# The first norm's factor behind the products: x turned as it lands, the factor applied to what comes out of PSUM

## The chip, the cores and the metric

The kernel runs on one core of one Trainium2 chip. Its time is the device time of one execution in microseconds (us), the median of three. The engines are named as the profile names them: PE is TensorE (PEld its weight loads), DVE VectorE, ACT ScalarE, POOL GpSimd and SP SyncE, which here only issues transfers. Each engine works through its own instructions in the order in which they were written, and engines wait for one another by semaphores.

## The reference, cut to what matters

Two layers over 256 tokens of 1024 features, in fp32. The change concerns the first norm and everything that the first projection feeds:

```python
hn = rms_norm(h, norm_mix_pre[l])        # x * rsqrt(mean(x*x) + eps) * g
p = hn @ w_in[l]                         # 1024 x 6912
p_rw, p_ret, g_rw, g_ret = _split(p, IN_SIZES)
y_rw = rwkv7_mixer(p_rw, rw_mu[l], ...)  # starts with p + (token_shift(p) - p) * mu
y_ret = retention_mixer(p_ret, positions)
merged = (jax.nn.sigmoid(g_rw) * (y_rw @ w_branch_rw[l])
          + jax.nn.sigmoid(g_ret) * (y_ret @ w_branch_ret[l]))
```

The factor rsqrt(mean(x*x) + eps) is one number for a token, and the weight g is one number for a feature. A product with w_in sums over features, so the factor of a token can be applied before it or behind it.

## The kernel before, in words

Each fp32 product is made of three fp32r products: x and every weight are split into a high part (`x_hi`, `w_hi`) and the rest (`x_lo`, `w_lo`), and TensorE adds hi\*hi, hi\*lo and lo\*hi in PSUM. The weights come as 1 MB units through a ring of four slots: SP loads unit u into `w_raw` when TensorE is done with unit u-4 (`unit_used`), ACT writes `w_hi` (L1394), DVE subtracts and writes `w_lo` (L1832). On ACT and DVE a call `ahead(u)` puts the splits up to unit u+2 into the engine's queue at that place, so the splits stand between the other work in a fixed order.

At the start SP loads x, the identity, the table of columns and unit 0. ACT squares x (L1427), GpSimd makes the factor, DVE scales x into `xn` (L1873), TensorE turns `xn` (L752), ACT writes `x_hi` times the norm's weight out of PSUM (L1493), DVE `x_lo` (L1879), and TensorE begins with unit 0 (L808, L813). Spare products of the identity (`keep_busy`, L709) stand ahead of the turns and behind them.

Units 0 to 6 ("rw") feed the RWKV mixer: ACT copies each unit's result out of PSUM into `psh` (L1511, L1514), and DVE mixes each token with the one before (L1970, L1972) into `pm`. The 22 units after them, counted from `FIRST["ret"]`, are 12 of retention, 8 of gates (12 to 19) and 2 of the RWKV branch (20 and 21). TensorE does them in quarters between the steps of the RWKV recurrence and the retention: `fill(step)` does as many quarters as the table `WEAVE` gives for a step, and `behind(step)` on ACT and DVE handles what is done by then. That table is the order of the whole section:

```python
"xa": 1, "xmv": 2, "s0": 2, "u1": 1, "s1": 3, "u2": 1, "s2": 1, "u3": 2, "y": 3,
"y2": 3, "yt": 4, "qk": 3, "sc0": 2, "o0": 3, "o1": 3, "stats": 6, "rest0": 0, "rest1": 2,
```

In `behind`, ACT takes the gates out of PSUM with a sigmoid (L1545) and then splits the next unit's high part. TensorE waits for that before it writes the same bank again: unit j of 16 to 19 waits for the gate j-4 (`gates_ev`), unit 20 for the gates 16 and 17, unit 21 for 18 and 19. On DVE `behind` is only the next unit's low part, and at the end the product with the gate. The recurrence has three rounds on DVE: an update (L2124), a state (L2132, L2134), then `behind`. Later come the norm of the heads (L2161 to L2172), `yrw_lo` (L2178), the scores times the decay (L2192), and the retention's norm, which ends in 16 products (L2219) for which TensorE waits before it turns the result (L1092).

## Time and profile before

| | |
|---|---|
| median of 3 runs | 1089.06 us (1088.99 to 1089.53) |
| profiled execution, its own time | 1088.86 us |
| its span | 1087.1 us |
| mean granted TensorE clock | 0.994 |
| PE busy | 1065.9 us, 98% |
| DVE busy | 735.0 us, 68% |
| ACT busy | 513.9 us, 47% |
| POOL busy | 197.9 us, 18% |
| bytes moved | 185.36 MB, mean 171 GB/s |
| w_lo on DVE (L1832) | 167 of 2361 ns |
| w_hi on ACT (L1394) | 166 of 1916 ns |

The span runs from the first to the last instruction of the profiled execution; its own time is 1.76 us longer. Busy shares are averages over the whole span, and a line's idle time is that of its engine just before it, with what ended it behind the arrow.

### The profile page before, as it was taken

Reading aid. Unit: us, or ns where it says so; the run is one execution under the profiler, and the core shown is the slowest. Engines: PE = TensorE matmul, PEld = TensorE weight load, DVE = VectorE, ACT = ScalarE, POOL = GpSimd, SP = SyncE. Lnnn points to the kernel's source line nnn. Section 1 sums busy time; section 2 is a strip of 40 time slices with the busy share of each in tenths; the row PEclk is TensorE's granted clock in tenths of the full one; section 3 lists DMA queues with packets and bytes.
Section 4 is the critical chain, followed back from the end, with each engine's and each line's share of the span. In section 5 each row is a group of like instructions: output and inputs, shape, how many; then the busy total and the mean of one; then the engine's idle time right before and its main releaser. Section 6 shows DMA issues by size and latency. Waiting matters only on the chain.

```text
span 1087.1 us, 19267 instructions
## 1 busy us (share of the span) xinstructions
PE 1065.9 (98%) x8012; PEld 943.6 (87%) x8012; DVE 735.0 (68%) x907; ACT 513.9 (47%) x602; POOL 197.9 (18%) x153
## 2 busy tenths in 40 slices
PE   7999999999999999999999999999999999999996
PEld 7978788999899999888888888889878898888885
DVE  6859555578678787547767644699856577675465
ACT  5373342554566555346434334644754544343353
POOL 2001262000002321000332400150400123322000
PEclk9989999999999999999999999999999999999998
DMA  8533323446465555555555555754433565555551
GB/s 282 192 117 117 118 80 118 120 165 230 156 207 170 184 193 183 193 166 193 182 179 184 189 194 180 257 162 156 159 117 102 178 223 187 183 186 191 194 193 39
DMA packets 125445, 185.36 MB, mean 171 GB/s; under 512 B 3200, under 2 KB 96944, under 8 KB 125376
## 3 DMA queue, kind: packets, MB, share of 16 engines
q1 hardware_dynamic: 123264, 177.60, 49.9%
q0 software_dynamic: 1968, 6.65, 1.9%
q8 instruction: 52, 0.85, 0.3%
q14 instruction: 17, 0.14, 0.0%
q10 hardware_dynamic: 144, 0.13, 0.0%
HBM read 183.31 MB, written 1.05 MB: 170 GB/s over the span
## 4 chain that ended last, share of the span: by engine, by line
PE 85%; DVE 7%; ACT 3%; DMA 2%; issue 2%; POOL 0%; SPq 0%; POOLq 0%; DVEq 0%; ACTq 0%
PE bank L637 26%; PE bank L624 21%; PE bank L597 20%; PE bank L689 4%; PE bank L767 3%; DVE w_lo L1832 2%; PE bank L912 2%; DVE xbc_f L2454 1%; PE bank L1362 1%; ACT w_hi L1394 1%; DMA w_raw<-in_w_out 1%; DMA w_raw<-in_ffn_w_up 1%; PE bank L716 1%; PE bank L1296 1%; PE bank L829 1%
## 5 line engine op out<-in xcount | busy, mean ns | idle before, releaser
L1832 DVE TENSOR_TENSOR w_lo<-w_raw,w_hi 128x2048 fp32r<-128x2048 f32 x167 | 392.8, 2361 | 187.5 <-ACT w_hi L1394 186.9
L1394 ACT ACTIVATE w_hi<-w_raw 128x2048 fp32r<-128x2048 f32 x166 | 316.4, 1916 | 149.4 <-DMA w_raw<-in_ffn_w_down 87.4
L597 PE MATMUL bank<-x_both,w_hi 128*128 128x256 f32 x1280 | 231.4, 283 | 0.2
L624 PE MATMUL bank<-x_both,w_hi 128*128 128x512 f32 x640 | 218.5, 394 | 0.0
L597 PEld LDWEIGHTS bank<-x_both,w_hi 128*128 128x128 f32 x1280 | 196.9, 189 | 1.8 <-issue 0.5
L597 PE MATMUL bank<-x_both,w_lo 128*128 128x256 f32 x640 | 180.3, 282 | 0.0
L624 PE MATMUL bank<-x_both,w_lo 128*128 128x256 f32 x640 | 166.1, 280 | 0.0
L624 PEld LDWEIGHTS bank<-x_both,w_hi 128*128 128x128 f32 x640 | 114.8, 188 | 20.5
L637 PE MATMUL bank<-w_hi,x_both 128*128 128x512 f32 x384 | 130.0, 406 | 0.1
L624 PEld LDWEIGHTS bank<-x_both,w_lo 128*128 128x128 f32 x640 | 120.5, 188 | 6.9
L597 PEld LDWEIGHTS bank<-x_both,w_lo 128*128 128x128 f32 x640 | 121.0, 189 | 0.0
L538 POOL CAST h_hi<-hid 128x512 f32 (+1 forms) x33 | 58.6, 1775 | 267.6 <-DVE hid L2341 135.1
L637 PEld LDWEIGHTS bank<-w_hi,x_both 128*128 128x128 f32 x384 | 73.2, 191 | 17.9 <-DVE w_lo L1832 0.5
L637 PE MATMUL bank<-w_hi,h_hi 128*128 128x512 f32 x216 | 84.9, 393 | 0.0
L637 PE MATMUL bank<-w_hi,h_lo 128*128 128x512 f32 x216 | 84.5, 391 | 0.0
L637 PE MATMUL bank<-w_lo,h_hi 128*128 128x512 f32 x216 | 83.8, 388 | 0.0
L637 PE MATMUL bank<-w_lo,x_both 128*128 128x512 f32 x192 | 76.4, 398 | 0.0
L481 POOL TENSOR_TENSOR norm_s<-norm_s 128x1 f32<-128x1 f32 x18 | 10.1, 560 | 282.1 <-DVE norm_s L1861 159.1
L1691 ACT ACTIVATE gate<-gate 128x512 f32<-128x512 f32 x20 | 12.6, 632 | 102.6 <-DVE gate L2335 102.6
L541 POOL TENSOR_TENSOR h_lo<-hid,h_hi 128x512 f32 (+1 forms) x33 | 51.3, 1553 | 4.7 <-POOL h_hi L538 3.9
L637 PEld LDWEIGHTS bank<-w_hi,h_lo 128*128 128x128 f32 x216 | 40.4, 187 | 9.5
L637 PEld LDWEIGHTS bank<-w_lo,h_hi 128*128 128x128 f32 x216 | 40.5, 188 | 8.9
(455 smaller groups left out, 1532.1 us busy)
## 6 DMA issues: line engine op xcount, KB each, us to landing
w_raw<-in_w_in SPq DMA_DIRECT2D x45, 1024.0 KB, 5.0
w_raw<-in_ffn_w_up SPq DMA_DIRECT2D x44, 1024.0 KB, 5.0
w_raw<-in_ffn_w_down SPq DMA_DIRECT2D x33, 1024.0 KB, 4.9
w_raw<-in_ffn_w_gate SPq DMA_DIRECT2D x22, 1024.0 KB, 5.1
w_raw<-in_w_out SPq DMA_DIRECT2D x12, 1024.0 KB, 4.9
w_raw<-in_w_branch_ret SPq DMA_DIRECT2D x4, 1024.0 KB, 5.1
w_raw<-in_ple_w_gate SPq DMA_DIRECT2D x4, 1024.0 KB, 5.0
w_raw<-in_w_branch_rw SPq DMA_DIRECT2D x2, 1024.0 KB, 5.8
```

Source lines behind the costliest of these rows:

```text
L538: pool.tensor_copy(h_hi[:, bass.ds(at(2 * j, it, 8), 2), :], hid[:, b, :].rearrange("p (i n) -> p i n", i=2)).then_inc(S(name + "_hhi"), 1)
L541: pool.tensor_tensor(h_lo[:, bass.ds(at(2 * j, it, 8), 2), :], hid[:, b, :].rearrange("p (i n) -> p i n", i=2), h_hi[:, bass.ds(at(2 * j, ...
L597: mm = pe.matmul(dst, w[:, w_slot, c0:c0 + P], x, start=(first and n == 0), stop=(last and n == 2))
L624: mm = pe.matmul(dst, w, x, start=(k == 0 and n == 0), stop=(k == KD - 1 and n == 1))
L637: mm = pe.matmul(pb[banks[m][c]][:, :], x[:, k0 + k, m * P:(m + 1) * P], w[:, u % RING, o:o + 512], start=(k0 + k == 0 and n == 0), stop=( ...
L689: mm = pe.matmul(pb[banks[m][c]][:, :], x[:, k_all, m * P:(m + 1) * P], w[:, (u + i) % RING, o:o + 512], start=False, stop=(i == 1 and k = ...
L716: tr = pe.transpose(pb[first_bank + 2 * m + k // 4][:, k % 4 * P:(k % 4 + 1) * P], xn[:, m, k * P:(k + 1) * P], ident)
L767: return pe.matmul(pb[4 + m][:, i * T:(i + 1) * T], x[:, k, m * P:(m + 1) * P], w[:, (u + i) % RING, k * T:(k + 1) * T], start=start, stop ...
L912: mm = pe.matmul(pb[first_bank + q][64 * dst:64 * dst + 64, o:o + 64], left(q, m, t, src), right(q, m, t, src), start=True, stop=True)
L1394: act.activation(w_hi[:, u % RING, :], w_raw[:, u % RING, :], ACT.Copy).then_inc(hi_split, 1)
L1691: act.activation(gate[:, j // 2 % 2, :], gate[:, j // 2 % 2, :], ACT.Silu).then_inc(S(name + "_gate"), 1)
L1832: dve.tensor_tensor(w_lo[:, u % RING, :], w_raw[:, u % RING, :], w_hi[:, u % RING, :], ALU.subtract).then_inc(lo_split, 1)
```

## The change

The identity is loaded first, then x, with the eight columns of the norm's weight between its halves; unit 0's weights come as two transfers, and the rest of the columns behind them. TensorE turns x itself as each half lands. `x_hi` and `x_lo` are made of the unscaled x. DVE splits the high part of unit 0 in two halves, and its low part is made half by DVE and half by GpSimd. Units 0 and 1 have their products with `w_lo` last. The factor, made meanwhile, is spread over the partitions by two products with the identity into bank 5 and copied to `x_scale`. DVE multiplies each "rw" unit by it out of PSUM (`to_scale`), ACT writes `(1 - mu)` times that, and DVE adds `mu` times the token before. The retention's blocks get the factor in ACT's copy, where a token is a partition. The gates are multiplied by DVE into `sig_rw` and `sig_ret` in `behind` (signal `gates_raw`), and ACT's sigmoid works on them in place. Unit j of 16 to 21 now waits for the same gates by `gates_raw`.

```diff
+            sp.dma_start(ident, kc[:, 0, :]).then_inc(S("ident_landed"), 16)
             for m in range(NHALF):
                 sp.dma_start(resid[:, m, :], x_d[m * P:(m + 1) * P, :]).then_inc(S(f"x_landed{m}"), 16)
-            sp.dma_start(ident, kc[:, 0, :]).then_inc(S("ident_landed"), 16)
-            sp.dma_start(cols[:, :], io["cols"]).then_inc(S("cols_landed"), 16)
+                if not m:
+                    sp.dma_start(cols[:, 0:8], io["cols"][:, 0:8]).then_inc(S("first_cols"), 16)
+            first_w = w_raw[:, 0, :].rearrange("p (k n) -> p k n", k=8)
+            sp.dma_start(first_w[:, 0:4, :], w_in_k[:, 0:4, 0:256]).then_inc(S("first_w"), 16)
+            sp.dma_start(first_w[:, 4:8, :], w_in_k[:, 4:8, 0:256]).then_inc(raw_landed[0], 16)
+            sp.dma_start(cols[:, 8:NCOL], io["cols"][:, 8:NCOL]).then_inc(S("cols_landed"), 16)
...
-            norm(0)
+            rsqrt(norm_s[:, 6:7], norm_s[:, 2:3], "norm_ms", 1, "norm_rt")
+            pool.wait_ge(S("first_hi"), 2)
+            pool.tensor_tensor(w_lo[:, 0, UNIT // 2:UNIT], w_raw[:, 0, UNIT // 2:UNIT], w_hi[:, 0, UNIT // 2:UNIT],
+                               ALU.subtract).then_inc(S("norm_xn"), 2)
+            rsqrt(norm_s[:, 7:8], norm_s[:, 3:4], "norm_ms", 2, "norm_rt")
...
-                            read("gates_ev", j - 15, j - 4)
+                            read("gates_raw", AGAIN["gates_raw"][1] + j - 15, j - 4)
                         elif j >= 20:
                             pe.wait_ge(S("rw_done"), 1)
-                            read("gates_ev", 6 + 2 * (j - 20), 17 + 2 * (j - 20))
+                            read("gates_raw", AGAIN["gates_raw"][1] + 6 + 2 * (j - 20), 17 + 2 * (j - 20))
...
+            turn_first()
+
+            for k in range(KD):
+                if k % 4 == 0:
+                    pe.wait_ge(S("first_hi"), k // 4 + 1)
+                pe.wait_ge(S("norm_hi"), k + 1)
+                for c in range(2):
+                    high_first(0, 4, c, k, x_hi, w_hi, start=(k == 0 and c == 0))
+                normed(0)(k)
+                for c in range(2):
+                    high_first(0, 4, c, k, x_lo, w_hi)
+            pe.wait_ge(S("norm_xn"), 4)
+            for k in range(KD):
+                if k == KD - 1:
+                    pe.wait_ge(S("norm_rt"), 2)
+                    for m in range(NHALF):
+                        pe.matmul(pb[5][:, m * P:(m + 1) * P], norm_s[:, 6 + m:7 + m].to_broadcast([P, P]), ident,
+                                  start=True, stop=True)
+                for c in range(2):
+                    mm = high_first(0, 4, c, k, x_hi, w_lo, stop=(k == KD - 1 and c == 1))
+            mm.then_inc(unit_used, 1)
...
+            def rw_kept(j, it):
+
+                act.wait_ge(S("rw_cp"), j + 1)
                 if j:
-                    act.activation(psh[:, j % 2, :, 1:T + 1], bank(j % 4, 2), ACT.Copy).then_inc(S("rw_cp"), 1)
-                else:
-                    for c in range(2):
-                        ins = act.activation(psh[:, 0, c, 1:T + 1], bank(3 * c, 2)[:, c, :], ACT.Copy)
-                    ins.then_inc(S("rw_cp"), 1)
-
-            in_step("rw", rw_copy)
+                    act.wait_ge(S("rw_pm"), 2 * j)
+                for i in range(2):
+                    ins = act.activation(act_w[:, i, :], psh[:, j % 2, i, 1:T + 1], ACT.Copy,
+                                         scale=keep[:, 2 * j + i:2 * j + i + 1])
+                ins.then_inc(S("rw_init"), 1)
...
+                        act.wait_ge(S("gates_raw"), AGAIN["gates_raw"][1] + j - 11)
+                        dst = (sig_rw if j < 16 else sig_ret)[:, 2 * (j % 4):2 * (j % 4) + 2, :]
+                        act.activation(dst, dst, ACT.Sigmoid).then_inc(S("gates_ev"), 1)
...
+            sum_squares(0, 0)
+            dve.wait_ge(S("first_cols"), 16)
+            first_lo(range(2))
+            dve.wait_ge(S("first_w"), 16)
+            first_w(0)
+            first_lo(range(2, 4))
+            dve.wait_ge(raw_landed[0], 16)
+            first_w(1)
+            dve.sem_inc(hi_split, 1)
+            first_lo(range(4, 8))
             dve.wait_ge(S("first_hi"), 1)
+            dve.tensor_tensor(w_lo[:, 0, 0:UNIT // 2], w_raw[:, 0, 0:UNIT // 2], w_hi[:, 0, 0:UNIT // 2],
+                              ALU.subtract).then_inc(S("norm_xn"), 2)
+            dve.sem_inc(lo_split, 1)
...
+            def to_scale(j):
+
+                dve.wait_ge(unit_used, FIRST["rw"] + j + 1)
+                if j >= 2:
+                    dve.wait_ge(S("rw_pm"), 2 * (j - 1))
+                dve.tensor_tensor(psh[:, j % 2, :, 1:T + 1], bank(j % 4 if j else 4, 2),
+                                  x_scale[:, :].unsqueeze(1).to_broadcast([P, 2, T]), ALU.mult).then_inc(S("rw_cp"), 1)
...
+            dve.wait_ge(unit_used, 1)
+            link(dve.tensor_copy(x_scale[:, :], pb[5][:, 0:T]))
+            for j in range(7):
+                to_scale(j)
+                ahead(FIRST["rw"] + j)
+                shift_mix(j)
...
+                while 12 + scaled_gates[0] < min(done, 20):
+                    j = 12 + scaled_gates[0]
+                    dve.wait_ge(unit_used, FIRST["ret"] + j + 1)
+                    if j == 16:
+                        dve.wait_ge(S("rw_done"), 1)
+                    dst = sig_rw if j < 16 else sig_ret
+                    dve.tensor_tensor(dst[:, 2 * (j % 4):2 * (j % 4) + 2, :], bank(4 + j % 4, 2),
+                                      x_scale[:, :].unsqueeze(1).to_broadcast([P, 2, T]),
+                                      ALU.mult).then_inc(S("gates_raw"), 1)
+                    scaled_gates[0] += 1
```

The first place is DVE's beginning. The names are x (`resid`), its turned parts (`x_both`) and the weights; the rows of before:

```order
L1861 SCALAR_TENSOR_TENSOR norm_s<-norm_s 128x1 [waits norm_ss]
L1873 TENSOR_SCALAR xn<-resid,norm_s 128x512 [waits norm_rt]
L1873 TENSOR_SCALAR xn<-resid,norm_s 128x512
L1861 SCALAR_TENSOR_TENSOR norm_s<-norm_s 128x1 [waits norm_ss]
L1873 TENSOR_SCALAR xn<-resid,norm_s 128x512 [waits norm_rt]
L1873 TENSOR_SCALAR xn<-resid,norm_s 128x512
L1890 CAST w_hi<-w_raw 128x2048 [waits raw_landed0]
L1879 SCALAR_TENSOR_TENSOR x_both<-bank,cols,x_both 128x256 [waits norm_hi,cols_landed]
L1879 SCALAR_TENSOR_TENSOR x_both<-bank,cols,x_both 128x256 [waits norm_hi] x7
```

and of the kernel changed:

```order
L1898 SCALAR_TENSOR_TENSOR norm_s<-norm_s 128x1 [waits norm_ss]
L1966 SCALAR_TENSOR_TENSOR x_both<-bank,cols,x_both 128x256 [waits norm_hi,ret_rc]
L1966 SCALAR_TENSOR_TENSOR x_both<-bank,cols,x_both 128x256 [waits norm_hi]
L1971 CAST w_hi<-w_raw 128x1024 [waits ret_qd]
L1966 SCALAR_TENSOR_TENSOR x_both<-bank,cols,x_both 128x256 [waits norm_hi] x2
L1971 CAST w_hi<-w_raw 128x1024 [waits raw_landed0]
L1966 SCALAR_TENSOR_TENSOR x_both<-bank,cols,x_both 128x256 [waits norm_hi] x4
L1984 TENSOR_TENSOR w_lo<-w_raw,w_hi 128x1024 [waits first_hi]
```

The two scalings and the one cast of before are gone; the eight `x_lo` now stand around two half casts, and half of `w_lo` follows them.

The second place is DVE in the rounds of the recurrence, from the state of the second round (`st`) on. Before:

```order
L2134 TENSOR_TENSOR st<-stmp,pc 128x256 [waits dve_step]
L1832 TENSOR_TENSOR w_lo<-w_raw,w_hi 128x2048 [waits hi_split,rw_st]
L2124 TENSOR_TENSOR a_rm<-a_rm,bank 64x256 [waits rw_up]
L2124 TENSOR_TENSOR a_rm<-a_rm,bank 64x256
L2132 TENSOR_TENSOR stmp<-bank,st 128x256 [waits rw_s]
L2134 TENSOR_TENSOR st<-stmp,pc 128x256 [waits dve_step]
L1832 TENSOR_TENSOR w_lo<-w_raw,w_hi 128x2048 [waits hi_split,rw_st]
```

Changed:

```order
L2207 TENSOR_TENSOR st<-stmp,pc 128x256 [waits dve_step]
L2071 TENSOR_TENSOR sig_rw<-bank,x_scale 128x512 [waits unit_used,rw_st]
L1869 TENSOR_TENSOR w_lo<-w_raw,w_hi 128x2048 [waits hi_split]
L2197 TENSOR_TENSOR a_rm<-a_rm,bank 64x256 [waits rw_up]
L2197 TENSOR_TENSOR a_rm<-a_rm,bank 64x256
L2205 TENSOR_TENSOR stmp<-bank,st 128x256 [waits rw_s]
L2207 TENSOR_TENSOR st<-stmp,pc 128x256 [waits dve_step]
L2071 TENSOR_TENSOR sig_rw<-bank,x_scale 128x512 [waits unit_used,rw_st]
L1869 TENSOR_TENSOR w_lo<-w_raw,w_hi 128x2048 [waits hi_split]
```

A multiplication by `x_scale` stands ahead of each `w_lo` whose `w_hi` ACT makes behind the same gate. ACT there, changed (before, the same rows read `sig_rw<-bank` and wait for `unit_used`):

```order
L1427 ACTIVATE w_hi<-w_raw 128x2048 [waits unit_used,raw_landed1]
L1583 ACT_TABLE_LOAD
L1583 ACTIVATE sig_rw<-sig_rw 128x512 [waits first_hi]
L1427 ACTIVATE w_hi<-w_raw 128x2048 [waits unit_used,raw_landed2]
L1583 ACTIVATE sig_rw<-sig_rw 128x512 [waits first_hi]
L1427 ACTIVATE w_hi<-w_raw 128x2048 [waits unit_used,raw_landed3]
```

Here `first_hi` is the semaphore that `gates_raw` shares. The sigmoid now waits for DVE's multiplication, and `w_hi` stands behind the sigmoid.

The third place is DVE between `yrw_lo` and the scores. Before:

```order
L2178 TENSOR_TENSOR yrw_lo<-ytmp,yrw_hi 128x1024 [waits rw_yhi]
L1832 TENSOR_TENSOR w_lo<-w_raw,w_hi 128x2048 [waits hi_split] x2
L2185 TENSOR_TENSOR qd_f<-resid,decay 128x512 [waits ret_small,ret_qf]
L2192 TENSOR_TENSOR sco<-bank,decay 128x512 [waits ret_s]
L2192 TENSOR_TENSOR sco<-bank,decay 128x512
```

Changed:

```order
L2251 TENSOR_TENSOR yrw_lo<-ytmp,yrw_hi 128x1024 [waits rw_yhi]
L2071 TENSOR_TENSOR sig_rw<-bank,x_scale 128x512 [waits unit_used]
L1869 TENSOR_TENSOR w_lo<-w_raw,w_hi 128x2048 [waits hi_split]
L2071 TENSOR_TENSOR sig_ret<-bank,x_scale 128x512 [waits rw_done,unit_used]
L1869 TENSOR_TENSOR w_lo<-w_raw,w_hi 128x2048 [waits hi_split]
L2258 TENSOR_TENSOR qd_f<-resid,decay 128x512 [waits ret_small,ret_qf]
L2265 TENSOR_TENSOR sco<-bank,decay 128x512 [waits ret_s]
L2265 TENSOR_TENSOR sco<-bank,decay 128x512
```

Two more multiplications stand between the two weight splits, and a third behind the first scores. At the end, DVE's last gate stands behind the 16 products (L2292 changed, L2219 before):

```order
L2292 SCALAR_TENSOR_TENSOR sg_rm<-bank,ret_s,sg_rm 128x128 [waits dve_step]
L2292 SCALAR_TENSOR_TENSOR sg_rm<-bank,ret_s,sg_rm 128x128 x15
L2071 TENSOR_TENSOR sig_ret<-bank,x_scale 128x512 [waits unit_used]
L1869 TENSOR_TENSOR w_lo<-w_raw,w_hi 128x2048 [waits hi_split]
L2298 TENSOR_TENSOR yret_lo<-bank,yret_hi 128x512 [waits ret_yhi] x4
```

## Rows read from the trace of the kernel before

**Rows 1.** TensorE's waits in the whole span: for what, us in total, times, longest.

```profile
PE bank L1076 <- DVE sco L2192: 0.9, 1, 0.9
...
PE bank L829 <- ACT act_w L1553: 0.4, 1, 0.4
```

**Rows 2.** Timeline 4 to 20: start, us, engine, line, operation, tiles, count, idle before.

```profile
4.46 0.63 ACT L1427 ACTIVATE xn<-resid 128x512 f32<-128x512 f32 x1 [2.44 <-DMA resid<-in_x]
...
6.03 2.50 PE L709 MATMUL bank<-consts 128*128 128x128 f32 x10 [6.03 <-DMA consts<-in_consts]
...
8.32 3.43 PE L752 MATMUL bank<-consts,xn 128*128 128x128 f32 x16
...
10.77 3.03 ACT L1493 ACTIVATE x_both<-bank,cols 128x256 fp32r<-128x256 f32 x8 [3.65 <-PE bank L752]
...
11.59 1.95 PE L709 MATMUL bank<-consts 128*128 128x128 f32 x16
...
11.72 3.23 DVE L1879 SCALAR_TENSOR_TENSOR x_both<-bank,cols,x_both 128x256 fp32r<-128x256 f32 x8 [0.30 <-ACT x_both L1493]
...
13.29 4.14 PE L808 MATMUL bank<-x_both,w_hi 128*128 128x256 f32 x32
...
19.24 1.92 ACT L1394 ACTIVATE w_hi<-w_raw 128x2048 fp32r<-128x2048 f32 x1 [3.64 <-DMA w_raw<-in_w_in]
```

**Rows 3.** Timeline 183 to 197, ScalarE and VectorE.

```profile
183.03 0.60 ACT L1545 ACTIVATE sig_rw<-bank 128x512 f32<-128x512 f32 x1 [3.66 <-PE bank L597]
...
183.52 1.91 ACT L1394 ACTIVATE w_hi<-w_raw 128x2048 fp32r<-128x2048 f32 x1
...
185.53 2.29 DVE L1832 TENSOR_TENSOR w_lo<-w_raw,w_hi 128x2048 fp32r<-128x2048 f32 x1 [0.49 <-ACT w_hi L1394]
...
189.25 0.74 DVE L2124 TENSOR_TENSOR a_rm<-a_rm,bank 64x256 f32<-64x256 f32 x2 [1.43 <-PE bank L993]
...
193.36 2.29 DVE L1832 TENSOR_TENSOR w_lo<-w_raw,w_hi 128x2048 fp32r<-128x2048 f32 x1 [0.49 <-ACT w_hi L1394]
...
195.69 0.77 DVE L2124 TENSOR_TENSOR a_rm<-a_rm,bank 64x256 f32<-64x256 f32 x2
```

**Rows 4.** Timeline 148 to 154, GpSimd.

```profile
149.89 2.66 POOL L519 TENSOR_TENSOR resid<-q_rm,trig 128x256 f32<-128x256 f32 x1
...
152.62 0.73 POOL L520 TENSOR_TENSOR q_rm<-resid 128x256 f32<-128x256 f32 x1
```

**Rows 5.** Timeline 212 to 229, rows of three engines.

```profile
218.33 1.23 DVE L2178 TENSOR_TENSOR yrw_lo<-ytmp,yrw_hi 128x1024 fp32r<-128x1024 f32 x1 [1.13 <-ACT yrw_hi L1616]
...
220.48 1.07 ACT L1622 ACTIVATE resid<-bank 128x512 f32<-128x512 f32 x2
...
222.09 1.16 PE L1054 MATMUL bank<-resid 64*128 64x128 f32 x16
...
226.33 0.68 DVE L2185 TENSOR_TENSOR qd_f<-resid,decay 128x512 f32<-128x512 f32 x1
...
226.94 1.27 DVE L2192 TENSOR_TENSOR sco<-bank,decay 128x512 f32<-128x512 f32 x2
```

**Rows 6.** The chain that ended last, in time: start, us, what.

```profile
189.21 1.62 PE bank L597 x12
...
194.19 3.05 PE bank L597 x24
...
238.82 13.01 PE bank L597 x108
```

**Rows 7.** Timeline 241 to 251, VectorE.

```profile
241.88 2.29 DVE L1832 TENSOR_TENSOR w_lo<-w_raw,w_hi 128x2048 fp32r<-128x2048 f32 x1
...
246.69 4.23 DVE L2219 SCALAR_TENSOR_TENSOR sg_rm<-bank,ret_s,sg_rm 128x128 f32<-128x128 f32 x16
```

**Rows 8.** Windows, TensorE: stretch, length, busy (count), granted clock, DMA, GB/s.

```profile
63.00:69.00 6.00, 6.00 (x19) 0.50 0.20 76
...
1080.00:1087.00 7.00, 0.00 (x0) 0.50 0.28 104
```

123 lines of the change are left out of this document (61 added, 62 removed).

## The prediction

> **What bounds the kernel now.** I read the page's busy times first, then TensorE's waits, then the timeline. TensorE is busy for 98% of the span. It is idle for some 21 us in all. The waits between its instructions are under a microsecond each; two of them lie in the part that the change touches, 0.9 for the retention scores and 0.4 ahead of the low-rank products [rows 1]. The rest is 6.03 before its first instruction [rows 2] and some 9 after its last. So TensorE is fed just in time nearly everywhere: whatever comes later for it by more than a small slack costs its full length, and nothing later gives it back. The question is therefore not how much work VectorE and ScalarE have (they are busy for 68% and 47%), but at which places a result that TensorE waits for moves behind something else in their queues.
>
> **The start: removed, moved, added.** Before, the identity lands at 6.03, TensorE turns x from 8.32, ScalarE writes x_hi from 10.77, and the first product starts at 13.29, its queue held by the eight spare matmuls until 13.54 [rows 2]. The factor of the norm no longer stands ahead of the turning. The identity is now the first transfer. It must land before 4.46, when half of x had landed after the same issue time [rows 2], and hardly before 2; I take 3.0. Then, with the durations of [rows 2]: five spare matmuls 2.5, to 5.5; 16 turns 3.4, to 8.9; eight spare ones 1.95, to 10.9. ScalarE's x_hi starts two turns into the second half, at 7.8, and ends at 10.8; VectorE's first pair of x_lo (0.4 each, from 3.23 for eight) and the first half of w_hi (0.6, half of the old cast) are done by about 10.2. So the first product is at 10.9. 32 products take 4.0, so it is 14.9 when the low part of unit 0's weights is wanted. VectorE has its half at 14.4 (x_hi seen at 8.8, eight x_lo 3.2, two casts 1.2, the subtraction 1.15, half of the 2.29 of [rows 3]). 16 low products 1.95 and the two short broadcast products 0.5 end unit 0 at 17.4 instead of 19.4: -2.0.
>
> GpSimd makes the other half of w_lo from about 11.6. A product of 128x256 on it took 0.73 alone and 2.66 while VectorE split a unit [rows 4], so 128x1024 ends at 14.5 if undisturbed, and VectorE's half may come behind it: start of the low products at 15.4 to 15.6, and the gain is -1.3. The Trainium skill, "SBUF — State Buffer", section "Who interferes with whom", says that a VectorE instruction with two SBUF inputs and a GpSimd instruction that reads SBUF hold one read port exclusively; the trace's 2.66 against 0.73 agrees. By it the start gives 1.3, without it 2.0. I take -1.6. Bounds: -0.3 if the identity lands at 4.46 (everything 1.5 later), -3.2 if it lands at 2 and nothing stalls. Unit 2 can't take this away: its weights landed at 19.24 [rows 2], and the split (1.92 and 2.29) has them ready by 23.6 at the latest; TensorE gets there at 17.4 + 5.8 = 23.2 to 23.8, and GpSimd's own loads, which shared the queues with it, are now issued later.
>
> **The token shift: moved.** VectorE scales out of PSUM where ScalarE copied; ScalarE's two kept parts follow it. Per unit this fits in the 5.7 us of a unit. At the last one it is in the open: ScalarE's path (two tables, Tanh, another table, Sigmoid) on which TensorE already waited [rows 1] begins when VectorE has scaled, not when TensorE is done. A product of 128x512 out of PSUM takes 0.64 [rows 5]; with the handover +0.75. The weight split that now stands between VectorE's scaling and its mixing (2.29) ends while ScalarE loads a table. Bounds 0.4 and 1.5.
>
> **The gates: added.** This is where I expect the loss. Unit 12 to 19 of the "ret" count are the gates. Before, ScalarE read each out of PSUM (0.60) and then split the next unit's high part (1.91); VectorE's low part waited for that [rows 3]. Now VectorE multiplies first, so in one place of the program VectorE's multiplication, ScalarE's sigmoid, ScalarE's w_hi and VectorE's w_lo stand in a row, and VectorE does nothing else in between. From the start of the multiplication: 0.65 + 0.05 + 0.49 (start to start of sigmoid and w_hi) + 1.91 + 0.10 = 3.2 until w_lo starts, 5.5 until VectorE is free.
>
> *The state recurrence.* VectorE comes to the first gate at 185.04 (w_lo at 185.53 less the 0.49 it waited) [rows 3]. w_lo now ends at 190.55, so the update of 189.25 starts 1.35 later and ends at 191.3. TensorE wanted it when its fill ended, at 189.21 + 1.62 = 190.8 [rows 6]: it stands until 191.5, +0.7. The second gate follows at 192.87 (193.36 less 0.49) + 0.75 = 193.6; w_lo ends at 199.1, the update at 199.9, TensorE goes on at 200.1. Before, it went on at 194.19 + 3.05 = 197.2 [rows 6]. Together +2.9. (The weights themselves are ready in time: a unit's split is made two units ahead.)
>
> *The middle.* The third gate costs nothing: ScalarE is loading a table at that moment. The fourth and fifth stand behind yrw_lo, in times of before without the shift so far: the multiplication at 219.6; w_hi ends at 222.7; only then does ScalarE copy q (220.48 before, 1.07 long), so the scores start at 223.9 instead of 222.1 [rows 5]: +1.8. w_lo ends at 225.1, then the fifth gate and the same row of four again, to 230.6; q's decay 0.68 and the two score products 1.27 follow, which started at 226.33 and 226.94 [rows 5]. VectorE ends them at 232.5 instead of 228.2: +4.3, the 1.8 included.
>
> *The end.* In the same way, without that 4.3: the seventh gate stands at 241.9 ahead of w_lo, which started at 241.88; it delays the block that ended at 250.92 (16 products, 4.23 from 246.69) [rows 7] by 3.2, to 254.15. The eighth gate comes only behind that block, and TensorE may not begin unit 21 (whose banks hold the last gates) before it: it reaches unit 21 after seven of the nine quarter units that fill 238.82 to 251.83 [rows 6], at 248.9, and now starts at 254.95: +6.0. VectorE's yret_lo then ends about when TensorE asks for it.
>
> **TensorE's clock.** The stalls become 0.7, 2.2, 1.8, 3.4 and 6.0 us of idle. In before the granted clock was 0.50 (1.2 GHz) from 63 to 69 with TensorE at work, behind a wait and narrow products, and 0.50 from 1080 on, 2 us after its last product [rows 8]; at the start the turns took about 0.21 each where the spare matmuls after them took 0.12 [rows 2]. If one idle stretch drops the clock, some 4 to 5.5 us of work run at half rate: +2 to +2.7. I take 2.2 in all (bounds 0, and 5.4 for two such falls). The Trainium skill, "TensorE: Matmul & The Clock Gate", section "HAM oscillation — how this bites in real kernels", has it that work after a long enough idle gap starts at 1.2 GHz; the row of 1080 agrees that the grant falls in idleness, and which of these stalls is long enough no row here shows. By it both long stalls would pay, and the sum would be some 3 us higher.
>
> **Sum.** -1.6 + 0.75 + 2.9 + 4.3 + 6.0 + 2.2 = +14.55. The profiled execution took 1088.86 (1.76 more than its span), 0.2 under the median of the runs, so 1103.4 from the one and 1103.6 from the other: I forecast 1103.5. The new x_scale copy (128x256), the factor on ScalarE's evacuations and keep add under a microsecond to queues that wait there anyway, which hides them; without that cover they cost 1 at most.
>
> **Rivals.**
> A: the new waits are hidden, and only the start and the tail of the token shift count: 1088.86 - 1.6 + 0.75 = 1088.0, or 1086.4 with the start at its bound. For it: VectorE and ScalarE both idle for microseconds between 184 and 240. Against it: their idleness lies before the places where the gates now stand, not behind them, and the slack of TensorE there is 0.5 to 3.5 us against 5.5. It decides if the update of 189.25 and the scores of 226.94 keep their distance to TensorE. 8%.
> B: only the end holds, since it needs no chain but one semaphore: the last gate behind the 16 products. 1088.86 - 1.6 + 0.75 + 6.0 + 1 = 1095.0. For it: the chains of four lean on handovers of 0.05 to 0.1 that no row shows in this order. 12%.
> C: both long stalls drop the clock, and the slower TensorE delays VectorE's next input too: 1103.5 + 3.2 = 1106.7, up to 1110. 16%.
> D: the gates stall as told, and the start gives nothing, as the halves of w_lo wait for one another and the first product isn't earlier than 12.3: 1103.5 + 1.3 = 1104.8; inside the range, 6%.
> The forecast as told: 58%.
>
> **Numbers.** Range 1095 to 1109: the low end is B, the high end most of C. 0.2% is 2.2 us, about what a measurement of this kernel can tell. Faster by more needs A with the start at its bound: 4%. Within it: 5%. Slower: 91%.
>
> **What would show it.** First product at 10.9 (12.3 would mean the late identity), unit 1 of the mixing at 17.4 to 18.1. The wait ahead of the low-rank products 1.2 instead of 0.4. New TensorE waits for the update of the recurrence (0.7 and 2.2), for the copied q (1.8), for the scores (3 to 4), and one of 6 ahead of the branch product that reads yrw, ended by VectorE's gate multiplication. In VectorE's rows each w_lo behind a gate starts 3.2 after the gate. Granted clock of 0.5 behind the long waits. I am wrong if TensorE's waits between 184 and 260 sum to less than 8 us, or if the start gains more than 3.

## The result and the profile after

The changed kernel takes 1105.8 us (median of 6 runs, 1103.5 to 1106.8). The kernel before took 1088.99 to 1089.53 in the three runs known to the prediction and 1085.46 to 1086.24 in three more; the ratio is 1.0164, with an interval of 1.0149 to 1.018. The change makes the kernel some 18 us slower. The forecast was 1103.5 with a range of 1095 to 1109.

The profiled execution of the changed kernel took 1104.88, its span is 1103.0, so 15.9 us more than the span of before. The page says where to look (busy tenths and the granted clock in 40 slices of 27.6 us):

```profile
PE 1071.2 (97%) x8016; PEld 949.9 (86%) x8016; DVE 736.1 (67%) x914; ACT 517.8 (47%) x608; POOL 201.1 (18%) x154
...
PE   8999999887999999999999999999999999999996
...
PEclk9989999988999999999999999999999999999999
```

No engine has noticeably more to do (TensorE 5 us more, VectorE 1, ScalarE 4, GpSimd 3). TensorE's row has three weaker slices, the eighth to the tenth (193 to 276 us), and the clock's row has two 8s in the last two of them that before does not have. TensorE's waits in the span (for what, us in total, times, longest), to be read against [rows 1]:

```profile
PE bank L611 <- issue: 6.6, 2, 5.8
PE bank L1109 <- DVE sco L2265: 3.4, 1, 3.4
PE bank L723 <- DMA consts<-in_consts: 2.6, 1, 2.6
PE bank L1043 <- DVE a_rm L2197: 2.0, 1, 2.0
PE bank L784 <- ACT x_both L1475: 1.8, 4, 0.7
PE bank L862 <- ACT act_w L1590: 1.4, 1, 1.4
PE bank L1087 <- ACT resid L1659: 1.0, 1, 1.0
PE bank L764 <- DMA resid<-in_x: 0.8, 1, 0.8
```

The 6.03 us of waiting for the identity have become 2.6. In their place stand the waits of the recurrence (L1043), the copied q (L1087), the scores (L1109) and unit 21 (L611, put down to "issue" because VectorE's gate had ended just before). Following TensorE through both traces gives the account: how much later than before it stands at the same instruction, and what each stretch added (rounded from hundredths).

| where | TensorE before | after | later by | added |
|---|---|---|---|---|
| last unit ahead of the low-rank products | 53.81 | 53.14 | -0.7 | -0.7 |
| low-rank products | 59.95 | 60.32 | +0.4 | +1.0 |
| end of the recurrence (L1017, now L1050) | 199.1 | 202.2 | +3.1 | +2.7 |
| products of a fill behind it | 205.0 | 208.6 | +3.6 | +0.5 |
| masked scores (L1076, now L1109) | 228.4 | 235.4 | +7.0 | +3.5 |
| product with the state (L1080, now L1113) | 237.7 | 247.3 | +9.7 | +2.6 |
| unit 21 | 248.9 | 264.5 | +15.5 | +5.9 |
| turning of the retention's output (L1092, now L1125) | 251.7 | 269.1 | +17.4 | +1.9 |
| up to 841.9 | | | +17.2 | -0.2 |
| last products | | | +16.0 | -1.2 |

The last line is the profile of before itself: between 825 and 863 every kernel traced here got 0.7 to 1.2 us ahead of it, though none changes that stage; before has a wait of 0.9 for w_lo at L689 there. The timed ratio is about 17.8 us, and its interval reaches from 16.2 to 19.6: it holds the 17.4 at the turning, and the 16.0 of the two profiled executions lies just outside.

The +2.6 and the +1.9 are not waits. Windows of the changed kernel (us, then the busy time of PE, PEld, DVE, ACT and POOL with counts, the granted clock, DMA):

```profile
235.00:241.00 6.00, 5.61 (x32) 5.28 (x32) 3.13 (x3) 2.43 (x2) 0.00 (x0) 0.50 0.01 3
241.00:244.00 3.00, 3.00 (x26) 2.93 (x25) 2.81 (x10) 0.00 (x0) 0.00 (x0) 1.00 0.00 0
262.00:268.00 6.00, 3.52 (x16) 3.55 (x17) 3.50 (x9) 2.43 (x2) 0.00 (x0) 0.50 0.17 59
```

Behind the wait of 3.4 and in and behind that of 5.8 the granted clock is 0.50; behind the 2.0 of the recurrence it stays at 1.00.

### The profile page after: what moved, and what is told of

The parts are those of the page before. It is cut to its first block, busy times and chain, and to the rows that moved or that the text cites. A ratio compares the mean times of both kernels' runs of the same rounds, so it can differ in the third digit from the quotient of the medians.

```text
span 1103.0 us, 19298 instructions
## 1 busy us (share of the span) xinstructions
PE 1071.2 (97%) x8016; PEld 949.9 (86%) x8016; DVE 736.1 (67%) x914; ACT 517.8 (47%) x608; POOL 201.1 (18%) x154
## 4 chain that ended last, share of the span: by engine, by line
PE 60%; DVE 5%; ACT 1%; issue 1%; POOL 0%; POOLq 0%; DVEq 0%; ACTq 0%
PE bank L638 20%; PE bank L651 19%; PE bank L611 9%; PE bank L703 4%; PE bank L784 2%; DVE w_lo L1869 2%; DVE xbc_f L2527 1%; PE bank L1395 1%; PE bank L1210 1%; PE bank L730 1%; PE bank L1329 1%; PE bank L1375 0%; PE bank L1353 0%; PE bank L1269 0%; PE bank L1250 0%
## 5 line engine op out<-in xcount | busy, mean ns | idle before, releaser
L1869 DVE TENSOR_TENSOR w_lo<-w_raw,w_hi 128x2048 fp32r<-128x2048 f32 x166 | 388.3, 2347 | 201.0 <-ACT w_hi L1427 200.6
L611 PE MATMUL bank<-x_both,w_hi 128*128 128x256 f32 x1248 | 225.3, 283 | 1.4 <-issue 0.8
L611 PEld LDWEIGHTS bank<-x_both,w_hi 128*128 128x128 f32 x1248 | 192.0, 189 | 2.5 <-issue 0.9
L611 PE MATMUL bank<-x_both,w_lo 128*128 128x256 f32 x624 | 175.8, 282 | 0.0
L638 PE MATMUL bank<-x_both,w_lo 128*128 128x256 f32 x640 | 166.8, 281 | 0.0
L638 PEld LDWEIGHTS bank<-x_both,w_hi 128*128 128x128 f32 x640 | 114.9, 188 | 19.7
L638 PEld LDWEIGHTS bank<-x_both,w_lo 128*128 128x128 f32 x640 | 120.6, 188 | 6.6
L611 PEld LDWEIGHTS bank<-x_both,w_lo 128*128 128x128 f32 x624 | 118.0, 189 | 0.0
```

What stands on the lines that cost most here:

```text
L611: mm = pe.matmul(dst, w[:, w_slot, c0:c0 + P], x, start=(first and n == 0), stop=(last and n == 2))
L638: mm = pe.matmul(dst, w, x, start=(k == 0 and n == 0), stop=(k == KD - 1 and n == 1))
L1869: dve.tensor_tensor(w_lo[:, u % RING, :], w_raw[:, u % RING, :], w_hi[:, u % RING, :], ALU.subtract).then_inc(lo_split, 1)
```

## The experiments

"Later by" below is always measured against the profiled kernel before, at the same instruction. For the waits' sizes I read traces; the timed ratios stand beside them with their intervals.

**1. Gates without the factor.**

```
-    act.wait_ge(S("gates_raw"), ...)
-    act.activation(dst, dst, ACT.Sigmoid)
+    act.activation(dst[...], bank(4 + j % 4, 2), ACT.Sigmoid)
     (VectorE's multiplication of a gate taken out; TensorE waits for the sigmoid, as before)
```

> The changed kernel, with the first norm's factor left out of the eight gate units alone: ScalarE takes each sigmoid straight from PSUM again, TensorE waits for the sigmoid, VectorE issues no product of a gate (the gates are computed without the factor; all else as in the changed kernel). Theory: nearly all of the 16 us lie in the two serial steps of these gates (VectorE's product, then ScalarE's sigmoid ahead of the next w_hi), with the stalls and the low clock behind the long ones. Then this kernel takes the time of before plus the rest (low-rank wait and the like, +0.5 to +1.0): 15 to 16.5 us less than the changed kernel, ratio to the kernel before 1.000 to 1.001. Rival: the reordered start or the token shift pushes the loads late and the stalls at the gates are where that shows. Then 4 us or more of the loss stay.

Measured: 1.0018 (1.0003 to 1.0034), 1089.48, a little above the 1.000 to 1.001 expected. TensorE is later by 0.4 us at the recurrence, by 0.4 at the scores and by 0.4 at the turning of the output, where the changed kernel was at 17.4. So 17 of the 17.4 us lie in the gates, with the stalls and the low clock behind them, as the theory has it; the rival's 4 us are not there.

**2. The order on ScalarE.**

```
     elif 12 <= j < 20:
+        ahead(FIRST["ret"] + done)          # w_hi first
         act.wait_ge(S("gates_raw"), ...)
```

> The changed kernel, with ScalarE's copy of the next weights (w_hi) issued ahead of the wait for the scaled gate; VectorE's order is as it was. Theory: what stalls TensorE in the recurrence and in the middle is that w_hi stands behind the wait for VectorE's product, so that w_lo begins 2.5 us after the unit's end and the step of the recurrence behind it is late. With w_hi first, w_lo waits 1.2 us or less, the stalls of 2.0 us (recurrence) and 3.4 us (scores) fall under 0.5 us, and the clock stays at full speed through the middle (2.6 us); the wait of 5.8 us at unit 21, whose gate is scaled behind the norm's products, becomes about 3.5 us at least and still drops the clock. Sum against the changed kernel: -10 to -12 us, 1.004 to 1.006 of the kernel before. Rival: VectorE's own 0.7 us a gate, not the order on ScalarE, makes the waits. Then the stalls fall by 0.6 us a gate at most, and the gain is under 4 us.

Measured: 1.0063 (1.0045 to 1.0082). VectorE in the recurrence, first in the changed kernel, then here (start, us, engine, line, operation, tiles, count, idle before):

```profile
185.55 0.69 DVE L2071 TENSOR_TENSOR sig_rw<-bank,x_scale 128x512 f32<-128x512 f32 x1
188.74 2.29 DVE L1869 TENSOR_TENSOR w_lo<-w_raw,w_hi 128x2048 fp32r<-128x2048 f32 x1 [2.50 <-ACT w_hi L1427]
190.95 0.74 DVE L2197 TENSOR_TENSOR a_rm<-a_rm,bank 64x256 f32<-64x256 f32 x2
```

```profile
183.06 0.69 DVE L2072 TENSOR_TENSOR sig_rw<-bank,x_scale 128x512 f32<-128x512 f32 x1
183.67 2.28 DVE L1870 TENSOR_TENSOR w_lo<-w_raw,w_hi 128x2048 fp32r<-128x2048 f32 x1
187.24 0.74 DVE L2198 TENSOR_TENSOR a_rm<-a_rm,bank 64x256 f32<-64x256 f32 x2 [1.29 <-PE bank L1026]
```

The multiplication is the same length in both. What differs is the 2.50 us behind it: there VectorE waited for a w_hi that waited for a sigmoid that waited for VectorE. With w_hi first, w_lo follows at once, and the update waits for TensorE and not TensorE for it. From the recurrence to the product with the state TensorE loses nothing more (-2.0 us at its end, -2.3 at 235). At the end it does:

```profile
PE bank L611 <- issue: 4.7, 2, 3.3
```

A wait of 3.3 at unit 21, and behind it a clock of 0.89 over 16 us: from -2.3 to +2.8, 5.1 us in one place. VectorE's order, not ScalarE's, is the cause there, since the last gate stands behind the 16 products.

**3. The same, and the last gate ahead of the products.**

```
     behind("o1")
+    gate_scaled(19)
     dve.wait_ge(S("ret_rt"), 1)
```

> The changed kernel with w_hi ahead of the wait for the scaled gate (as in e_hi_first) and, on VectorE, the last gate scaled ahead of the norm's products and not behind them. Theory: the stall of 3.3 us that e_hi_first still has at unit 21 has its cause in VectorE's order alone; with the last gate scaled at the end of its unit, unit 21 starts with no wait over 0.5 us, the clock stays up, and in its place TensorE waits up to 1.5 us for the retention's output (VectorE's products now stand 0.7 us later and ended 0.75 us before they were needed). Some 4 us less than e_hi_first; 1.001 to 1.003 of the kernel before. Rival: the norm's products get so late that the same time is lost at the turning of the retention's output (over 3 us of wait there); then it is no faster than e_hi_first.

Measured: 1.002 (1.0005 to 1.0035), and in the trace the end costs 0.5 us (+1.2 to +1.7) instead of 5.1, with a wait of 0.33 at the turning. Two changes of order, without an instruction less, have taken away the 17 us of the gates.

**4. The clock by itself.** Spare products in the stalls, which leave the waits as they are.

```
     fill("sc0")
+    keep_busy(24, 1)
     pe.wait_ge(S("ret_rc"), 17)
...
+    if j == 21:
+        read("gates_raw", ..., 17)
+        keep_busy(44, 6)
```

> The changed kernel, with spare products of the identity on TensorE in the two long stalls: 24 (2.9 us at the full clock) ahead of the masked scores' product, 44 (5.4 us) ahead of unit 21, in banks that nothing reads at that time. The waits themselves stay. Theory: of the 16 us some 4.6 are the low clock behind these two stalls (2.6 and 2.0 us), because TensorE stood idle. With the stalls filled the granted clock stays at 1.00 from 218 to 275 us, both stalls end when they ended before, and the kernel is 4 to 4.6 us faster than the changed one (1.011 to 1.013 of the kernel before). Rival: the clock falls there for the low activity of the narrow products behind the stalls (64 partitions, 128 columns), not for the idle stretch. Then it falls with the spare products too, and nothing is gained.

Measured: 1.0189 (1.0154 to 1.0224), nothing gained. I had sized it wrongly: each spare product is two passes of 0.115 us. In the trace they run from 231.75 to 237.27 and from 257.52 to 267.51, so they outlast the stalls by some 2 and 4 us, but the clock is at 1.00 throughout. The rival is already out; the price was not yet measured. So again with 13 and 23:

> e_clock_fill again with the number of spare products cut to the length of the stalls. Each spare product of that run was two passes and took 0.23 us, not 0.12, so that 24 and 44 of them lasted 5.5 and 9.9 us where the stalls last 3.4 and 5.8 us; here 13 (3.0 us) and 23 (5.3 us). Theory: the clock stays at 1.00 from 218 to 275 us as it did in e_clock_fill, and TensorE is held up by no more than its two waits: the turning of the retention's output begins about 4.6 us earlier than the 269.11 us of the changed kernel, and the kernel is 4 to 4.6 us faster. Rival: nothing is gained, since the spare products only take the place of the low clock.

Measured: 1.0136 (1.0109 to 1.0162). The same windows, first of the changed kernel, then of this one:

```profile
218.00:245.00 27.00, 22.55 (x187) 21.44 (x186) 16.85 (x22) 9.81 (x10) 2.18 (x3) 0.87 0.37 127
245.00:275.00 30.00, 24.18 (x198) 23.76 (x197) 19.88 (x54) 12.90 (x13) 1.14 (x2) 0.89 0.33 109
```

```profile
218.00:245.00 27.00, 25.49 (x241) 24.34 (x241) 15.88 (x24) 9.81 (x10) 2.18 (x3) 1.00 0.48 166
245.00:275.00 30.00, 29.37 (x254) 29.18 (x253) 24.64 (x56) 13.32 (x13) 1.13 (x2) 1.00 0.40 138
```

Between the recurrence and the turning of the output it loses 10.0 us (+1.6 to +11.6), the changed kernel 14.4 (+3.1 to +17.4): 4.4 us are the low clock, 10.0 the waits. The timed gain, 3 us, is smaller, with intervals that reach 4.4.

**5. The start.** The columns of the parameters behind x's second half.

```
     for m in range(NHALF):
         sp.dma_start(resid[:, m, :], ...)
-        if not m:
-            sp.dma_start(cols[:, 0:8], ...)
+    sp.dma_start(cols[:, 0:8], ...)
```

> The changed kernel, with the first eight columns of the parameters (128 rows of 32 bytes) loaded behind the second half of x and not between the halves. Theory: that small transfer holds up the second half, which landed at 7.7 us after the span's start, and the 0.84 us in which TensorE waited for it puts back the rise of its clock, so that the sixteen spare products take 3.28 us and not 1.95. Then the second half lands by 6.9 us, TensorE turns x without a pause, the spare products take about 2.2 us, and the first product of unit 0 starts at 11.0 to 11.3 us and not at 12.55; the low products of unit 0 follow as soon as the low parts are there, 0.5 to 1 us earlier. Rival: the second half lands when it does because of the bandwidth that the transfers share; then its landing moves by less than 0.3 us. The kernel's whole time moves by less than 1 us either way.

Measured: 1.0153 (1.0129 to 1.0177) against 1.0164, too little for the ratio to tell. The traces do. TensorE up to the first product of unit 0, in the changed kernel:

```profile
2.64 2.50 PE L723 MATMUL bank<-consts 128*128 128x128 f32 x10 [2.64 <-DMA consts<-in_consts]
...
4.95 1.97 PE L764 MATMUL bank<-consts,resid 128*128 128x128 f32 x8
...
7.76 1.97 PE L764 MATMUL bank<-consts,resid 128*128 128x128 f32 x8 [0.84 <-DMA resid<-in_x]
...
9.52 3.28 PE L723 MATMUL bank<-consts 128*128 128x128 f32 x16
...
12.55 4.08 PE L772 MATMUL bank<-x_both,w_hi 128*128 128x256 f32 x32
```

and with the columns later:

```profile
2.72 2.50 PE L722 MATMUL bank<-consts 128*128 128x128 f32 x10 [2.72 <-DMA consts<-in_consts]
...
5.36 3.66 PE L763 MATMUL bank<-consts,resid 128*128 128x128 f32 x16
...
8.83 1.98 PE L722 MATMUL bank<-consts 128*128 128x128 f32 x16
...
10.56 4.08 PE L771 MATMUL bank<-x_both,w_hi 128*128 128x256 f32 x32
```

The turns run without a pause, the spare products take 1.98 us instead of 3.28, the first product is 2.0 us earlier, and at the last unit ahead of the low-rank products TensorE is at -1.7 instead of -0.7. How much of that is the transfer's doing, the other traces say. Seven traces (the changed kernel, experiments 1 to 4 and 8) have the columns between the halves of x: TensorE waits for x in all of them, 0.2 to 1.9 us. Five (5, 6, 7, 9, 10) have them behind: none waits. At the last unit TensorE stands at -0.6 to -0.8 in six of the seven (-1.5 in experiment 2) and at -1.4 to -2.4 in the five. That the transfer of 4 KB between the halves delays the second half is borne out. Part of it is the turn in SP's queue: the second half is issued at 2.11 behind it, some 0.5 us later than without it. Whether the 128 short rows do the rest is not shown. That the pause keeps the clock down is not: with 1.3 us of wait the clock was up all the same. The rows of experiment 3, whose start is that of the changed kernel:

```profile
8.16 1.10 PE L764 MATMUL bank<-consts,resid 128*128 128x128 f32 x8 [1.27 <-DMA resid<-in_x]
9.09 1.95 PE L723 MATMUL bank<-consts 128*128 128x128 f32 x16
11.20 2.05 PE L772 MATMUL bank<-x_both,w_hi 128*128 128x256 f32 x15 [0.15 <-DVE w_hi L1972]
```

Eight turns in 1.10 instead of 1.97, the first product at 11.20 instead of 12.55, and yet TensorE is at -0.8 at the last unit there, hardly better than the -0.7: it then waits 0.9 us for w_lo. What x's late half costs goes through VectorE's queue, and the late clock of the changed kernel's trace was covered by it.

**6. More of the start.**

```
     (the edit of 5)
-BUSY = {0: (5, 8), ...
+BUSY = {0: (5, 2), ...
-    first_lo(range(2))
     dve.wait_ge(S("first_w"), 16)
     first_w(0)
-    first_lo(range(2, 4))
+    first_lo(range(4))
     (unit 1 in the order of tiles of units 2 to 6)
```

> The changed kernel with four edits at the start: the first columns of the parameters loaded behind x's second half (as in e_cols_later), two spare products and not eight ahead of the first product, VectorE's first cast of weights ahead of the first low parts of x, and unit 1 multiplied tile by tile in the order of the later units. Theory: the first product of unit 0 is held by the spare products and by that cast. It starts at 9.3 to 10.0 us and not at 10.56 as in e_cols_later, the low products of unit 0 then wait 1 to 1.5 us for w_lo (VectorE and GpSimd finish it at 15.4 us now, some 0.5 us earlier here), and unit 1 takes 5.35 us and not 5.75. At the start of unit 2 some 1 us is left against e_cols_later, 2 against the changed kernel. Rival: unit 1's length has nothing to do with the order of its tiles, and w_lo sets the end of unit 0; then it is within 0.3 us of e_cols_later.

Measured: 1.0159 (1.0133 to 1.0185); first product at 8.85; 1.17 us of wait for w_lo ahead of the low products, and -2.3 us at the last unit: 0.6 more than in 5, where I had expected 1. VectorE's queue, not TensorE's, now sets the end of unit 0. Unit 1 did not get shorter by the order of its tiles: 5.8 us here, 5.7 in 5, where 5.35 was expected.

**7. GpSimd's half of w_lo.** (With the edit of 5.)

```
-    pool.tensor_tensor(w_lo[:, 0, UNIT // 2:UNIT], ...)
+    dve.tensor_tensor(w_lo[:, 0, UNIT // 2:UNIT], ...)
```

> e_cols_later, with all of unit 0's low parts computed on VectorE, in two instructions, and none on GpSimd. Theory: the halves of 2.15 us (VectorE) and 2.41 us (GpSimd) take so long because they run side by side and hold each other up; alone, VectorE takes 1.15 us for a half, as its instruction on a whole unit (2.29 us) says, so that the first half is ready 1.0 us earlier than in e_cols_later and both are ready within 0.2 us of when they are now. GpSimd's help is then worth nothing. Rival: VectorE's 2.15 us for a half have another cause (the first weights' layout); then both halves take 2.15 us, w_lo is 2 us late, and TensorE waits 2.7 us for it and not 0.74.

Measured (one execution): the halves in 5, then here.

```profile
11.82 2.42 POOL L502 TENSOR_TENSOR w_lo<-w_raw,w_hi 128x1024 fp32r<-128x1024 f32 x1 [4.26 <-DVE w_hi L1970]
...
13.17 2.16 DVE L1983 TENSOR_TENSOR w_lo<-w_raw,w_hi 128x1024 fp32r<-128x1024 f32 x1
```

```profile
12.17 1.22 DVE L1980 TENSOR_TENSOR w_lo<-w_raw,w_hi 128x1024 fp32r<-128x1024 f32 x1
13.30 1.22 DVE L1983 TENSOR_TENSOR w_lo<-w_raw,w_hi 128x1024 fp32r<-128x1024 f32 x1
```

VectorE needs 2.16 us for half a unit beside GpSimd and 1.22 alone. Two halves alone end 2.35 us after the first began, with GpSimd's help 2.16: the second engine is worth 0.2 us. TensorE's own place can't price it: its 16 turns took 2.41 us here and 3.66 in 5, so that everything behind them was early (first product at 9.36, -2.4 us at the last unit). The Trainium skill, "SBUF — State Buffer", section "Who interferes with whom", has it that such a VectorE instruction (two inputs in SBUF) and a GpSimd instruction that reads SBUF exclude one another; these rows agree.

**8. The token shift without the factor.** (As in the kernel before: ScalarE's copy, VectorE's subtraction and mix.)

> The changed kernel, with the factor left out of the seven units of the token shift: ScalarE copies each unit from PSUM, VectorE subtracts and mixes, as in the kernel before (the factor is left out of that part of the result; the start and the gates are as in the changed kernel). Theory: the 1.0 us that is lost between TensorE's last unit before the low-rank products and those products themselves (0.42 us of wait before, 1.42 us in the changed kernel) lies in the chain VectorE, ScalarE, VectorE behind the last unit. Then the wait is 0.4 to 0.6 us here and everything from there to the gates lies 0.8 to 1.0 us earlier. Rival: ScalarE's tanh is what is late, since ScalarE splits weights of a later load ahead of it; then the wait stays over 1.2 us.

Measured (one execution): the wait at the low-rank products is 0.38 and not 1.42, and TensorE is there at -0.7 and not at +0.4: the chain behind the last unit costs 1.0 us.

This trace shows something more. It has the wait of 3.4 us for the scores, as the changed kernel has, but not the low clock behind it:

```profile
PE bank L1109 <- DVE sco L2265: 3.4, 1, 3.4
```

```profile
218.00:245.00 27.00, 22.25 (x212) 21.09 (x212) 15.87 (x22) 9.81 (x10) 2.19 (x3) 1.00 0.48 166
```

From the scores to the product with the state TensorE loses nothing here (+6.0 at both), where the changed kernel loses 2.6. So a wait of that length does not bring the low clock every time.

**9. All orders mended.** Edits of 2 and 6, gate 18 and its w_lo between the two halves of the statistics, gate 19 between factor and products.

> All that the runs so far point to: w_hi ahead of the wait for the gate (e_hi_first); the start of e_start; VectorE's gate 18 and the split of weights behind it moved between the first and the second half of the retention's statistics, where VectorE stood idle for 4.5 us; the last gate scaled between the norm's factor and its products. Theory: the gates then cost nothing on TensorE (stalls under 0.5 us each, clock at 1.00), and what is left against the kernel before is the low-rank wait (+0.4 us) against the start (-1.5 to -2 us). 0.9985 to 1.0 of the kernel before; in the profile a span of 1085 to 1086.5 us. Rival: the start's gain is eaten up by the pace of the loads as in the changed kernel, and the low-rank wait stays: then 1.000 to 1.001.

Measured: 1.0004 (0.9988 to 1.0021), 1084.4 to 1091.1 in 12 runs. In its trace the gates cost nothing: -0.5 at the low-rank products, -0.3 at the recurrence, -1.1 at the turning, -1.2 at 700. (The start gave less than the same start in 6: -1.5 at the last unit instead of -2.3.) Then the clock falls in a stage that no edit touches, and +1.7 us is where TensorE stands at 731:

```profile
700.00:705.00 5.00, 5.00 (x36) 4.64 (x34) 3.41 (x3) 4.24 (x4) 0.00 (x0) 0.91 0.62 218
705.00:710.00 5.00, 5.00 (x20) 4.61 (x21) 4.46 (x11) 2.36 (x2) 0.72 (x1) 0.50 0.22 84
710.00:715.00 5.00, 5.00 (x21) 4.01 (x21) 5.00 (x5) 0.00 (x0) 4.64 (x2) 0.91 0.00 0
```

The ratio fits the rival's number, but not its reason: TensorE was still 1.2 us ahead at 700, and what took that away was the fall of the clock behind it.

**10. The low-rank wait and the halves of w_lo.** (With all of 9.)

```
-    pe.wait_ge(S("rw_lora"), 2)
-    pe.wait_ge(S("rw_pm"), 14)
+    pe.wait_ge(S("rw_lora"), 1)
     low_rank(0, ...)
     ...
     fill("low_rank")
+    pe.wait_ge(S("rw_lora"), 2)
+    pe.wait_ge(S("rw_pm"), 14)
```

> e_best, with two edits more: unit 0's low parts on VectorE alone, TensorE beginning the low products of unit 0 when the first half is there; and the low-rank products split, ScalarE's tanh starting at the first of the last two mixes and TensorE waiting for the tanh alone (the wait for the sigmoid stands ahead of its own product). Theory: the low products of unit 0 start 1.0 us earlier than in e_best, and the wait at the low-rank products falls from 1.46 to 0.3 to 0.8 us. Some 1.5 us less than e_best: 0.9985 to 0.9995 of the kernel before, and at the gates TensorE stands 1.5 to 2 us earlier than in the kernel before. Rival: the low clock behind the low-rank products comes from those stages themselves and grows as the wait shrinks, so that the shift at the recurrence stays above -1 us and the ratio at 1.000.

Measured: 0.9975 (0.9959 to 0.999), median 1083.63 of 12 runs: faster than both kernels. Of the low-rank wait 0.3 us is left, and the low clock behind it is gone. The window 62 to 70 of before, then of this kernel:

```profile
62.00:70.00 8.00, 8.00 (x30) 6.85 (x31) 5.12 (x5) 7.73 (x9) 0.00 (x0) 0.57 0.28 107
```

```profile
62.00:70.00 8.00, 8.00 (x39) 6.18 (x40) 7.60 (x6) 6.26 (x6) 0.00 (x0) 1.00 0.16 45
```

TensorE is at -1.4 us ahead of the low-rank products and at -4.6 behind them. ScalarE's tanh did not come earlier against TensorE's last unit (it still follows a table load of 1.28 us); what shortened the wait is that TensorE doesn't wait for the second table and the sigmoid. The edit also moves the product that needs the sigmoid to a later place, and which of the two kept the clock up, the shorter wait or the new order, is not shown.

**11. Whose gain is that?** The low-rank edit in the kernel before, alone.

> The kernel before, with the low-rank edit of e_tail_low alone (ScalarE's tanh starts at the first of the last two mixes, TensorE waits for the tanh alone, and for the sigmoid ahead of its own product). In e_tail_low the wait at the low-rank products was gone, the granted clock stayed at 1.00 there where it is at 0.50 for some 6 us in the kernel before, and TensorE stood 4.6 us earlier from there on, of which 1.4 us came from the start. Theory: the other 3.2 us have nothing to do with the change and are to be had in the kernel before as well: its wait of 0.42 us goes, its clock stays up, and it is 3 us faster (0.996 to 0.998 of the kernel before), so that the changed kernel's start is worth 1 to 2 us at most at the end. Rival: in the kernel before the wait was only 0.42 us and is not what puts the clock down; then the clock still falls to 0.50 there and the gain is under 0.5 us, and e_tail_low's gain belongs to the change's own start with it.

Measured: 0.9992 (0.998 to 1.0004), 1086.28. In its trace the clock is at 1.00 from 62 to 70 and TensorE at -3.8 us from 90 on, as the theory has it; but the timed gain is 0.9 us, outside its 0.996 to 0.998. The trace of before that I compared with had the fall of the clock at the low-rank products, and its runs differ in their clock: the mean granted clock goes from 0.991 to 0.997, the times from 1091.2 down to 1084.4. The 7 us at 0.50 from 1080 on [rows 8] alone make a mean of 0.997, so by that estimate the fastest run had no fall ahead of them. An edit that prevents a fall gains only where it would have come. At which places the clock fell in the runs without a trace is not on record. By the two ratios the changed kernel, with its orders mended, is some 1.8 us faster than the kernel before with the same edit (0.9975 against 0.9992, spans 1081.8 and 1083.8; the intervals overlap, so this is not shown beyond doubt).

## Why the prediction came out as it did

*What bounds the kernel* held: TensorE is fed just in time, and each wait that the change made is found at its end, nearly unchanged over 850 us.

*The start, -1.6: wrong in size.* Measured -0.7 at the last unit. The step that failed is "16 turns 3.4, to 8.9; eight spare ones 1.95, to 10.9": it let x's second half be there when it was wanted. It landed at 7.7, behind the small transfer of columns that the change puts ahead of it, and x_lo and w_lo on VectorE came later with it. The first product came at 12.55, the spare ones at the low clock. With that transfer moved the first product comes at 10.56, within 0.4 us of the 10.9 of the forecast, and TensorE is at -1.7 (experiment 5); in experiment 2, where TensorE waited only 0.2 us for x's half, at -1.5. VectorE's half of w_lo took 2.15 us beside GpSimd and not the 1.15 that it was counted at, as the allowance for the two halves (low products from 15.4 to 15.6) had it: they start at 15.38 in experiment 5, and at 16.48 in the changed kernel, a microsecond late like all ahead of them. Rival D's number was nearer (not earlier than 12.3), but its reason, the halves of w_lo, is not what held the first product.

*The token shift, +0.75:* measured 1.0 (experiment 8), inside the bounds.

*The recurrence, +2.9:* measured 2.7, with stalls of 0.4 and 2.0 for 0.7 and 2.2. The row of four is exactly there: w_lo starts 3.2 us after the gate (185.55 to 188.74), and experiment 2 shows that the order on ScalarE is its cause.

*The middle, +4.3:* measured 3.5, or 4.0 with the 0.5 just ahead of it; the wait for the copied q was 1.0, where I had 1.8.

*The end, +6.0:* measured 5.9, a wait of 5.8.

*The clock, +2.2: wrong in size, right in kind.* Measured 4.5 between the traces (2.6 and 1.9) and 4.4 by experiment 4. The term was a middle between no fall and two; both long stalls brought one, as in rival C, and the stalls of 2.0 and less did not. That was not bound to happen: experiment 8 has the same wait of 3.4 us with the clock at 1.00. The Trainium skill ("TensorE: Matmul & The Clock Gate", section "HAM oscillation — how this bites in real kernels"), by which both long stalls would pay, agrees with the changed kernel's trace, but not with the first stall in experiment 8.

The start gave 0.9 less, the token shift and the clock cost 0.3 and 2.3 more, and the gates took 1.1 less than told; the 0.5 behind the recurrence had no term. That makes the 17.4 at the turning against +14.55; the 16.0 at the end is below it by what the profile of before loses between 825 and 863. The forecast of 1103.5 is 2.3 below the median, inside the range, and rival C's 1106.7 was nearer, by its mechanism too. That the misses partly cancelled is luck. Against the timed runs the difference is larger since the profiled kernel before was among its slower executions, as experiment 11 shows.

Rivals A and B are out: the waits were not hidden, and the chains of four held in every place.

Left open: what caused the extra 0.5 us behind the recurrence (a gap of 0.82 put down to "issue"; it comes and goes between kernels); why the clock fell behind a wait of 3.4 us in the changed kernel and not in experiment 8; and why it falls between 702 and 721 in seven of the fourteen traces (1.1 to 1.4 us in experiments 2, 6, 8, 10 and 11, 2.8 and 2.9 in 5 and 9) and in the others not.

## What to carry to other kernels

When an operation is moved to another engine, look at what stands behind the new wait in the old engine's queue: here a sigmoid needed by nobody soon held back the weights that everything needed, and placing the weights' copy ahead of that wait gave back the larger part of the 17 us at no cost. Price a long idle gap on TensorE at its length plus a share for the clock that can be nothing: here the gaps of 5.8 us brought the low clock in all five traces that have them (1.9 us in the changed kernel), those of 3.3 and 3.4 us in four of five (2.6 in the changed kernel, none in experiment 8). And compare an unchanged kernel's several runs before a gain of 0.2% is believed: its own stages can fall to the low clock in one execution and not in the next.

## What the runs showed that I had not expected

- The clock's first rise falls at different moments in kernels with one and the same start: with 0.84 us of pause in TensorE's first 8 us the sixteen spare passes took 3.28 us (the changed kernel), with 1.27 us of pause 1.95 (experiment 3). The Trainium skill, "TensorE: Matmul & The Clock Gate", section "Part 1: The HAM clock gate (the "warmup" mystery)", says that the number of products at the low clock differs from run to run for the same kernel; these rows agree.
- A stage of narrow products behind a short wait runs at either level of the clock. From 62 to 70 the granted clock was between 0.50 (experiment 3) and 0.79 (experiment 2) in twelve traces, with waits of 0.38 to 1.5 us ahead of it, and 1.00 in experiments 10 and 11, where the wait is 0.3 us or none.
- A transfer of 4 KB (128 rows of 32 bytes), issued between two of 512 KB, put the second one off: 0.2 to 1.9 us of wait in seven traces, none in the five without it.
- The length of a wait did not decide on the clock: behind 3.4 us it stayed at 1.00 in experiment 8, and behind 1.8 us for the copied q in experiment 6 it fell (0.66 from 225 to 230, and the 16 products there took 1.86 us instead of 1.16).
- GpSimd's help with an elementwise operation out of SBUF that VectorE does as well was worth 0.2 of 1.2 us.
